# Loading the later token tiles of a decoder layer without waiting for the projection's second weight block

## What was changed

SyncE's program no longer waits for the second projection block before it issues the fifth token tile. The wait for a free buffer (`nbf_rdy`) stays. Nothing else differs.

```diff
@@ sp_program
             for k in range(16):
-                if k == 4:
-                    loaded(y, "wu", 1)
                 if k >= 4:
                     y.wait_ge(nbf_rdy, k - 3)
                 y.dma_start(out=xt[k % 4], in_=x_prev[k] if k < 8 else x_own[k - 8]).then_inc(xt_ld[k % 4], 16)
```

## What the kernel has to compute

```python
c_act = jax.nn.silu(c)
mod = (c_act @ w_ada[l] + b_ada[l])[:, None, :]
sh1, sc1, g1, sh2, sc2, g2 = jnp.split(mod, N_MOD, axis=-1)
h = _modulate(x, sh1, sc1)            # layernorm(x) * (1 + scale) + shift
y = _hybrid_mixer(h, w_in[l], ...)    # proj = h @ w_in; u_ssm = proj[..., :1024]; then a scan over the tokens
x = _layernorm(ALPHA * x + g1 * y, ln1_g[l], ln1_b[l])
...
```

## Baseline

| | |
|---|---|
| time, median of 3 runs | 1959.85 us (1954.95 to 1965.12) |
| profiled execution, its time | 1953.86 us |
| its span, slowest core | 1952.3 us (cores 1924.6 to 1952.3) |
| TensorE matmul busy | 1699.2 us (87%) |
| VectorE busy | 947.0 us (49%) |
| ScalarE busy | 503.8 us (26%) |
| share of the chain that ended last | PE 60%, DMA 18%, DVE 13% |
| in that chain, waits for `w_ada` in the arena | 14% |
| direct queue (tiles, small loads, stores), whole span | 125.26 MB, 19.5% of 16 engines |
| casting queue (weights), whole span | 130.65 MB, 38.2% of 16 engines |

### Profiler output for the unedited kernel

The page is one execution under the profiler, slowest core; times in us unless marked ns, Lnnn a source line. Parts: engine busy times, 40 slices in busy tenths (PEclk is TensorE's granted clock), DMA queues, the critical chain, the costliest instruction groups (busy, mean ns, idle before and its releaser), DMA issues.

```text
span 1952.3 us, 25125 instructions; the slowest of 8 cores (1924.6 to 1952.3 us)
## 1 busy us (share of the span) xinstructions
PE 1699.2 (87%) x9156; PEld 797.7 (41%) x9156; DVE 947.0 (49%) x1514; ACT 503.8 (26%) x735; POOL 49.3 (3%) x71
## 2 busy tenths in 40 slices
PE   0348899999974959688998979999999999999996
PEld 0324445444432424233444424444444444444443
DVE  7745776663755757666685454300242003300278
ACT  2325654333410102110455310033101330023111
POOL 0000000000000000000000000000000000000000
PEclk9869999999997979899999989999999999999998
DMA  9995124649789787799046972444344433443622
GB/s 212 171 168 193 67 44 93 140 103 169 146 211 215 196 220 205 206 226 281 40 67 174 223 206 44 87 87 77 58 82 87 85 58 74 87 87 61 128 115 86
DMA packets 67159, 257.51 MB, mean 132 GB/s; under 512 B 4960, under 2 KB 5216, under 8 KB 62176
## 3 DMA queue, kind: packets, MB, share of 16 engines
q0 software_dynamic: 33200, 130.65, 38.2%
q1 hardware_dynamic: 33840, 125.26, 19.5%
HBM read 369.76 MB, written 16.78 MB: 198 GB/s over the span
## 4 chain that ended last, share of the span: by engine, by line
PE 60%; DMA 18%; DVE 13%; issue 4%; ACT 4%; DVEq 0%; SPq 0%; ACTq 0%; POOLq 0%
PE bank L370 33%; PE bank L732 19%; DMA s_arena<-w_ada 14%; PE bank L707 4%; DMA s_cdb<-w_ada 3%; DVE s_side L1409 2%; DVE s_side L1408 2%; DVE s_arena L1598 1%; ACT s_cdb L1022 1%; ACT s_cdb L1096 1%; DVE s_arena L1497 1%; DVE s_arena L1464 1%; DVE s_arena L1496 1%; ACT s_arena L767 1%; DVE s_arena L1608 1%
## 5 line engine op out<-in xcount | busy, mean ns | idle before, releaser
L370 PE MATMUL bank<-s_arena 128*128 128x512 bf16 x4608 | 1024.0, 383 | 4.4 <-DVE s_arena L1425 1.5
L370 PEld LDWEIGHTS bank<-s_arena 128*128 128x128 bf16 x4608 | 451.4, 99 | 550.4 <-issue 31.5
L732 PE MATMUL bank<-s_arena 128*128 128x512 bf16 x2048 | 444.5, 380 | 0.0
L732 PEld LDWEIGHTS bank<-s_arena 128*128 128x128 bf16 x2048 | 200.9, 98 | 243.4 <-issue 3.0
L1569 DVE TENSOR_TENSOR s_arena<-bank,s_arena 128x512 f32<-128x512 f32 x96 | 66.4, 692 | 411.9 <-PE bank L732 411.9
L1072 ACT ACTIVATE s_cdb<-bank 128x512 f32<-128x512 f32 x128 | 76.4, 597 | 615.7 <-PE bank L370 615.7
L1408 DVE SCALAR_TENSOR_TENSOR s_side<-s_arena,s_cact,s_side 128x512 f32<-128x512 f32 x84 | 63.0, 750 | 124.5 <-DMA s_arena<-w_ada 120.3
L707 PE MATMUL bank<-s_arena 128*128 128x512 bf16 x512 | 115.8, 387 | 8.7 <-DVE s_arena L1467 7.9
L996 ACT ACTIVATE s_arena<-bank 128x512 f32<-128x512 f32 x64 | 38.2, 597 | 321.7 <-PE bank L370 257.2
L379 PE MATMUL bank<-s_cb,s_arena 128*128 128x1 bf16 x512 | 14.9, 165 | 93.7 <-DMA s_arena<-w_ada 93.7
L1608 DVE TENSOR_TENSOR s_arena<-bank,s_arena 128x512 f32<-128x512 f32 x32 | 22.0, 688 | 131.5 <-PE bank L732 131.5
(11 more groups left out here) (217 smaller groups left out, 1178.6 us busy)
## 6 DMA issues: line engine op xcount, KB each, us to landing
s_arena<-w_ff POOLq DMA_DIRECT2D x32, 2048.0 KB, 12.9
s_arena<-w_ada SPq DMA_DIRECT2D x96, 512.0 KB, 5.4
s_arena<-w_in POOLq DMA_DIRECT2D x12, 2048.0 KB, 18.9
s_arena<-w_ada POOLq DMA_DIRECT2D x8, 2048.0 KB, 24.7
s_arena<-x_own SPq DMA_DIRECT2D x16, 1024.0 KB, 9.0
s_cdb<-w_ada SPq DMA_DIRECT2D x32, 512.0 KB, 5.2
s_arena<-x_prev SPq DMA_DIRECT2D x8, 1024.0 KB, 14.5
ga_d<-s_side SPq DMA_DIRECT2D x32, 256.0 KB, 2.4
```

What stands on the lines that cost most here:

```text
L370: i = t.matmul(fb(b)[:, 0:cols], lhsT=lhs(kc), rhs=rhs(kc), start=(kc == 0), stop=(kc == n - 1))
L732: i = t.matmul(fb(b), lhsT=aT(f)[:, j * 128:(j + 1) * 128], rhs=w[:, f, :], start=(f == 0), stop=(f == 15))
```

## Forecast, written ahead of the run

The prediction took the core to be bound by its DMA engines, not TensorE, around the change. Delay of 12.4 us less 2.9 and 1.5 us back gave +8.0 us on 1959.85 us: 1968 us, range 1957 to 1977 us.

## Timing with the edit

The edit cost 0.6% of the run time.

Over 16 runs each, the kernel took 1974.65 us (median) with the change and 1960.78 us before. The ratio is 1.006, with a 95% interval of 1.0035 to 1.0085: on 1959.85 us that is +11.8 us (+6.9 to +16.7). The medians include some slow runs, in which the cores of one die had a lower granted TensorE clock; the ratio compares only the runs without this, 13 with the change.

A forecast was written before the change was run, and what follows sets the result against it.

The forecast's parts named there:

- What bounds the stretch: From 100 to 124 us: DMA engines full at 169 GB/s, TensorE working 8.21 of 24 us and waiting for each modulation block.
- The displacement: During the modulation blocks: four early tiles of 1.05 MB, 3.1 us each, delay the last blocks by 12.4 us.
- All of it reaches the end: After the last modulation blocks: everything hung on them is delayed too, by an estimated full 12.4 us.
- The refund: At the third pair's transposes: 2.9 us of TensorE idle and 1.5 us of slow transposes come back.
- The sum: Whole kernel: 12.4 - 2.9 - 1.5 = +8.0 us on 1959.85 us; slower by over 0.5% given 0.42.
- The way to the other side: Early tiles use transfer time the weights leave unused, nothing is delayed, only 4.4 us come back: 1955.5 us; no separate chance.

## Review

### Why the prediction was right, and which of its terms was mis-sized

The main cause: the four early tiles pass the DMA engines while these are full with weights that TensorE waits for, and push those weights back by their own transfer time. TensorE begins with eight blocks of weights for the modulation and waits for each to land. With the change it started the seventh 12.7 us later (mean of eight cores); with the same four loads made early, and made again at their old place, so that on average nothing was won back, the kernel took 12.5 us more than before; with an eighth of the bytes at the same early times it took 2.0 us more (-1.4 to +5.3).

Point by point:

- **What bounds the stretch.** The prediction said that the DMA engines are full there and TensorE waits for each modulation block. It held: from 100 to 124 us the DMA engines of core 3 (the slowest core of the traced execution before) were full before and after, and moved 169 and 214 GB/s. One row was read loosely: 123.78 us is where the seventh block's matmuls start after 10.27 us of idle, not where they end; no term rests on it.
- **The displacement.** It was put at 4 x 3.1 = 12.4 us, from the direct queue's share of the engines and its bytes. Measured: 12.7 us for four tiles and 6.8 us for two; with the four loaded twice it was 12.5 us. That is 3.1 to 3.4 us a tile.
- **All of it reaches the end.** Forecast, and shown by the kernel that makes the four loads early and again late: +12.5 us at the seventh modulation block, +12.3 us at the start of a later stage (267 us before), +12.5 us in the time (+7.8 to +17.4).
- **The refund.** Here the step failed in size. The tiles are handled in pairs, and TensorE transposes each pair. The prediction gave back 2.9 us of TensorE's idle before the third pair's transposes and 1.5 us of slow transposes behind it, 4.4 us in all, read from core 3. On that core 4.1 us came back between the seventh block (13.0 us late) and the fourth pair's transposes (9.0 us late): 0.32 us of the idle stays, and the transposes, which before ran at a granted clock of 0.51 behind the idle, run at full clock. But only four of the eight cores (0, 3, 4 and 7) had that wait in full, 2.7 to 3.6 us, and the lower clock behind it; they won 3.1 to 4.2 us. On the other four the wait was 0.3 to 1.6 us, and their transposes were not slow: they won at most 0.7 us, and one lost 0.3 us. The mean over the cores was 12.7 - 10.6 = 2.1 us.
- **The sum.** 12.4 - 4.4 = +8.0 us was forecast, +11.8 us (+6.9 to +16.7) was measured. With the displacement and the mean refund as measured it is 12.7 - 2.1 = +10.6 us. The predicted 1968 us is 6.7 us under the median of 1974.65 us, and that median lies inside the range of 1957 to 1977 us. Half of the chances went to a change within half a per cent; the ratio of 1.006 is just beyond it, and as its interval begins at 1.0035, the side of that bound isn't settled.
- **The way to the other side.** If the tiles had used transfer time that the weights leave free, the kernel would have come out 4.4 us faster. There was none: the third modulation block, issued 8.5 us before the first two early tiles, still landed late, and TensorE had it at 66.58 us in place of 60.83 us. From 48.4 to 66.6 us the weight queue had 102.7% of core 3's engines before; with the change it had 68.8% and the tiles 33.1%.

The Trainium skill, in DMA: Bandwidth & Descriptors (Issuing engines are not separate DMA queues), says that transfers started from different engines end up on the same 16 DMA engines and interleave there. The trace agrees: tiles from SyncE's queue delayed a block from GpSimd's queue by 5.75 us, though the block had been issued first.

The waiting that the change set out to remove was real: VectorE idled 13.6 us for the fifth tile before, as this row of core 3 shows.

```profile
154.94 2.47 DVE L1179 BATCH_NORM_STATS2 s_stat<-s_arena 128x6 f32<-128x512 f32 x4 [13.58 <-DMA s_arena<-x_prev]
```

Little of it was on the path. ScalarE evicted a projection group until 158.85 us on core 3, and idled only the last 2.6 us before it took the root of the third pair's variance, the step that waits for these statistics.

The two profiled executions differ by 29.8 us (1953.86 and 1983.67 us), more than the ratio. The means of their eight cores are 10.8 us apart at 267 us; the rest opens later. There the clock differs: from 267 to 1900 us the slowest core with the change (core 2) had a mean granted clock of 0.95, and the slowest before (core 3) 0.97. That rest isn't put down to the change: over the runs behind the ratios the mean span of the eight cores was 1945.6 us before (25 runs) and 1959.5 us with the change (13 runs), while these two executions had 1940.6 and 1965.6 us. What made those two lie to either side wasn't tried. The difference of those means, 13.9 us, is 3.1 us more than at 267 us. It lies within the interval, and whether anything beyond the start of the kernel adds to it isn't shown.

### What to carry to other kernels

Where the DMA engines are full, an earlier load isn't free: price it by its bytes, see which transfers it overtakes, and try holding it back until the last transfer that the critical engine waits for has landed. Here that took the cost away (ratio 0.9993, 0.9973 to 1.0013) without a gain that can be told from none. A wait that looks needless may be what orders the traffic. Read a refund on all cores before it goes into the sum: here the wait on the slowest core's page was all but absent on four of the eight, and in another kernel with the same displacement it stood on other cores.

### What the runs showed of the hardware that was not expected

Small rows cost more than their bytes. The four tiles cut to 1 KB a partition carry an eighth of the bytes and displaced 3.0 us, about 0.8 us each, where an eighth of the full tile's 3.2 us is 0.4 us. The packets of core 3 point the same way. With the cut tiles, from 48.2 to 62.5 us:

```profile
q1 hardware_dynamic: 288, 0.26, 9.4%
```

That is 288 packets for two tiles, as with full ones, and 9.4% of 14.3 us, or 0.7 us a tile, where the full tile's packets took 3.0 us. Each is one execution, and one size only.

Issued first isn't moved first. The third modulation block, issued 8.5 us ahead of two tiles, lost 5.75 us to them on core 3, because its bytes had still to pass. The second block, whose bytes were passing when the tiles were issued at 46.69 us, lost nothing: TensorE had it at 48.42 us, and its mean start over the cores was 0.1 us later than before.

TensorE's clock made a short wait dearer. Of the 16 core traces of the kernel before and of the one that loads the four tiles twice, eight show an idle of 2.2 to 3.6 us before the third pair's transposes, and all eight a lowered granted clock behind it (0.50 to 0.69 in a stretch of 3.4 to 4.6 us); the other eight idled 0.3 to 1.8 us and show 1.00. From the third pair's transposes to the fourth's the first eight took 13.4 to 13.8 us, the others 12.2 to 12.3 us. This is what these traces show, not a limit that was searched for.
